# The S5 stage of a four-layer trunk: the four products of the forward turn are added by TensorE in place of VectorE

## The edit

The products of the forward turn are written to `c_sp` in bf16, four planes of them in place of two sums, and `y_chunk` multiplies each by its output weights and adds all in PSUM. The minus of one of them is put in by a `scalar_tensor_tensor`. The sample columns, which needed no turn, move to a tile of their own, `c_ss`, with narrow matmuls of 16 columns. The last state of each row (`c_Xp`, an output) is made by small operations of four elements.

```diff
-    c_sp = at("c_sp", [128, 2, 4, NBS], BF16, offset=w_at[2] + 8192)
+    c_sp = at("c_sp", [128, 4, 4, NB], BF16, offset=w_at[2] + 8192)
+    c_ss = lay("c_ss", [128, 2, 4, NSEQ], BF16)
...
-                        for ri in range(2):
+                        for i4 in range(4):
                             for kk in range(4):
-                                ins = pe.matmul(ps[32 * kk:32 * kk + 32, bk, o:o + n], lhsT=ctw(c, j, ri, kk),
-                                                rhs=c_sp[:, ri, kk, 0:n], start=False, stop=(ri == 1),
+                                ins = pe.matmul(ps[32 * kk:32 * kk + 32, bk, o:o + NB], lhsT=ctw(c, j, i4 // 2, kk),
+                                                rhs=c_sp[:, i4, kk, :], start=False, stop=(i4 == 3),
                                                 tile_position=(0, 32 * kk), skip_group_check=True)
+                        if len(js) == 1:
+                            for ri in range(2):
+                                for kk in range(4):
+                                    ins = pe.matmul(ps[32 * kk:32 * kk + 32, bk, NB:NBS], lhsT=ctw(c, j, ri, kk),
+                                                    rhs=c_ss[:, ri, kk, :], start=False, stop=(ri == 1),
+                                                    tile_position=(0, 32 * kk), skip_group_check=True)
...
                 for ri in range(2):
-                    own(dve.tensor_copy(c_sp[:, ri, :, NB:NBS], c_X0[:, ri, 4 * c:4 * c + 4, :]))
-
-                own(TT(tA, wre, cos, ALU.mult))
-                own(TT(tB, wim, sin, ALU.mult))
-                own.wait()
-                own(TT(c_sp[:, 0, :, 1:NB], c_tA[:, :, 0:NB - 1], c_tB[:, :, 0:NB - 1], ALU.subtract))
-                own(TT(c_Xp[:, 0, 4 * c:4 * c + 4].unsqueeze(2), c_tA[:, :, NB - 1:NB], c_tB[:, :, NB - 1:NB], ALU.subtract))
-                own.wait()
-                own(TT(tA, wre, sin, ALU.mult))
-                own(TT(tB, wim, cos, ALU.mult))
-                own.wait()
-                own(TT(c_Xp[:, 1, 4 * c:4 * c + 4].unsqueeze(2), c_tA[:, :, NB - 1:NB], c_tB[:, :, NB - 1:NB], ALU.add))
-                TT(c_sp[:, 1, :, 1:NB], c_tA[:, :, 0:NB - 1], c_tB[:, :, 0:NB - 1], ALU.add).then_inc(s_sp, 1)
+                    own(dve.tensor_copy(c_ss[:, ri], c_X0[:, ri, 4 * c:4 * c + 4, :]))
+
+                xp = [c_Xp[:, ri, 4 * c:4 * c + 4].unsqueeze(2) for ri in range(2)]
+                a, e, l = slice(0, NB - 1), slice(1, NB), slice(NB - 1, NB)
+                own(TT(xp[0], c_wre[:, :, l], cos[:, :, l], ALU.mult))
+                own(TT(tA[:, :, 0:1], c_wim[:, :, l], sin[:, :, l], ALU.mult))
+                own(TT(xp[1], c_wre[:, :, l], sin[:, :, l], ALU.mult))
+                own(TT(tB[:, :, 0:1], c_wim[:, :, l], cos[:, :, l], ALU.mult))
+                own(TT(c_sp[:, 0, :, e], c_wre[:, :, a], cos[:, :, a], ALU.mult))
+                own(dve.scalar_tensor_tensor(c_sp[:, 1, :, e], c_wim[:, :, a], -1.0, sin[:, :, a], ALU.mult, ALU.mult))
+                own(TT(c_sp[:, 2, :, e], c_wre[:, :, a], sin[:, :, a], ALU.mult))
+                own.wait(own.n - 3)
+                own(TT(xp[0], xp[0], tA[:, :, 0:1], ALU.subtract))
+                own(TT(xp[1], xp[1], tB[:, :, 0:1], ALU.add))
+                TT(c_sp[:, 3, :, e], c_wim[:, :, a], cos[:, :, a], ALU.mult).then_inc(s_sp, 1)
                 own.wait()
```

More of the change, by code:

```diff
@@ L351, in build @@
     c_t1 = at("c_tab1", [128, 2, 4, NB], F32, offset=w_at[2])
-    c_sp = at("c_sp", [128, 2, 4, NBS], BF16, offset=w_at[2] + 8192)
+    c_sp = at("c_sp", [128, 4, 4, NB], BF16, offset=w_at[2] + 8192)
+    c_ss = lay("c_ss", [128, 2, 4, NSEQ], BF16)
+    assert lay.at <= keep_at
     c_Xp = at("c_Xp", [128, 2, 32], F32, offset=keep_at + 2176)
```

## What the kernel has to compute

```python
def s5_block(h, s_re, s_im, ...):
    u = h @ w_in
    ...                                  # ab = exp(lam * dt), bb from b
    bu_re = einsum('blgh,gph->blgp', u_blk, bb_re)
    bu_im = einsum('blgh,gph->blgp', u_blk, bb_im)
    # x[t] = ab * x[t-1] + bu[t], complex, an associative scan over t
    _, _, xs_re, xs_im = lax.associative_scan(comb, (a_re, a_im, bu_re, bu_im), axis=1)
    y = einsum('blgp,ghp->blgh', xs_re, cr) - einsum('blgp,ghp->blgh', xs_im, ci)
    y = y + d_skip * u
    g = gelu(y)
    o_a, o_b = split(g @ w_glu, 2)
    return o_a * sigmoid(o_b), last_state_re, last_state_im
```

## Where the time went without the edit

| | before |
|---|---|
| time, median of 3 runs (us) | 3385.27 (3381.91 to 3388.82) |
| profiled execution, its own time (us) | 3395.98 |
| its span, slowest core, core 6 (us) | 3394.9 |
| spans of the 8 cores (us) | 3364.5 to 3394.9 |
| PE / DVE / ACT busy (us) | 2884.7 / 1532.5 / 1353.5 |
| share of the chain that ended last: PE / DVE / ACT | 70% / 15% / 5% |

### Its profile

One profiled execution on the slowest core, in us unless ns is written; L12 is line 12 of the kernel. 1 busy time (PEld: TensorE's weight loads), 2 busy tenths in 40 slices (PEclk: granted clock), 3 DMA queues, 4 the chain that ended last, 5 costly groups with the idle time before them and its releaser, 6 DMA issues.

```text
span 3394.9 us, 47069 instructions; the slowest of 8 cores (3364.5 to 3394.9 us)
## 1 busy us (share of the span) xinstructions
PE 2884.7 (85%) x17120; PEld 1391.1 (41%) x17120; DVE 1532.5 (45%) x2853; ACT 1353.5 (40%) x2219; POOL 88.9 (3%) x143
## 2 busy tenths in 40 slices
PE   0797989999677669999986578899998988999993
PEld 0443444444233324444443434344444443444442
DVE  0454456732577624765146955322123553212224
ACT  0542543332688643433442111533433534343323
POOL 0000000000000000000000000000000000000000
PEclk9898999999798889999988789999998998999996
DMA  8201322331200531242112391221123004112002
GB/s 136 85 1 29 53 51 65 77 78 25 32 1 1 50 31 25 71 96 53 26 32 110 116 50 16 41 50 26 26 50 69 1 4 75 26 25 51 1 1 103
DMA packets 108432, 157.65 MB, mean 46 GB/s; under 512 B 49760, under 2 KB 51952, under 8 KB 105072
## 3 DMA queue, kind: packets, MB, share of 16 engines
q0 software_dynamic: 48576, 92.54, 17.4%
q1 hardware_dynamic: 59632, 62.09, 7.7%
HBM read 218.25 MB, written 28.88 MB: 73 GB/s over the span
## 4 chain that ended last, share of the span: by engine, by line
PE 70%; DVE 15%; ACT 5%; issue 4%; SPq 3%; DMA 2%; DVEq 0%; ACTq 0%; another core or an unknown queue 0%
PE ps L629 69%; SPq L215 2%; ACT sq L1052 1%; DVE p_tab L1418 1%; DVE xn_all L1397 1%; SPq L545 1%; DMA xin<-xp 1%; PE ps L633 1%; DVE xnTb L1397 1%; DVE xc L1847 1%; DVE c_wre L1956 1%; DVE c_wim L1956 1%; DVE p_tt L1418 1%; DMA y_p<-yo 1%; DMA h_s<-stin 1%
## 5 line engine op out<-in xcount | busy, mean ns | idle before, releaser
L629 PE MATMUL ps<-xn_all,W 128*128 128x512 bf16 (+1 forms) x5120 | 945.6, 344 | 36.6 <-DVE xn_all L1397 33.7
L629 PE MATMUL ps<-hb,W 128*128 128x512 bf16 (+1 forms) x5120 | 936.3, 343 | 31.4 <-DVE x L1405 30.7
L1405 DVE TENSOR_TENSOR x<-ps,x 128x512 f32<-128x512 f32 (+1 forms) x720 | 424.7, 597 | 1050.7 <-PE ps L629 1048.2
L1102 ACT ACTIVATE rl<-ps 128x512 f32<-128x512 f32 (+1 forms) x640 | 332.1, 519 | 1034.1 <-PE ps L629 1032.4
L629 PEld LDWEIGHTS ps<-xn_all,W 128*128 128x128 bf16 x5120 | 436.4, 98 | 531.1 <-issue 55.3
L629 PEld LDWEIGHTS ps<-hb,W 128*128 128x128 bf16 x5120 | 433.3, 98 | 521.9 <-issue 44.6
L1107 ACT ACTIVATE hb<-rl 128x512 bf16<-128x512 f32 (+1 forms) x640 | 355.1, 555 | 60.3 <-ACT rl L1102 1.9
L629 PE MATMUL ps<-xnT,W 128*128 128x512 bf16 (+1 forms) x1280 | 237.0, 349 | 25.7 <-DVE xnT L1710 22.4
L629 PE MATMUL ps<-xnTb,W 128*128 128x512 bf16 (+1 forms) x768 | 181.5, 394 | 39.7 <-DVE xnTb L1397 26.7
L1397 DVE SCALAR_TENSOR_TENSOR xn_all<-x,gffn,rs 128x512 bf16<-128x512 f32 (+1 forms) x160 | 92.9, 653 | 214.2 <-ACT rs L1064 214.2
L629 PE MATMUL ps<-sq,onesb 128*128 128x512 bf16 (+1 forms) x360 | 95.8, 421 | 104.4 <-ACT sq L1052 102.8
(11 more groups left out here) (245 smaller groups left out, 2083.5 us busy)
## 6 DMA issues: line engine op xcount, KB each, us to landing
W<-w_ff POOLq DMA_DIRECT2D x64, 1024.0 KB, 13.9
c_wt<-w_scr SPq DMA_DIRECT2D x8, 1280.0 KB, 7.4
W<-w_in_a POOLq DMA_DIRECT2D x8, 1024.0 KB, 14.4
xin<-xp SPq DMA_DIRECT2D x16, 512.0 KB, 8.9
t_scr<-p_tab SPq DMA_DIRECT2D x8, 1024.0 KB, 4.6
c_tab<-t_scr SPq DMA_DIRECT2D x8, 1024.0 KB, 9.4
y_p<-yo SPq DMA_DIRECT2D x16, 512.0 KB, 2.7
W<-w_out_a POOLq DMA_DIRECT2D x4, 1024.0 KB, 25.1
```

Of the source, the lines that this page charges most:

```text
L629: ins = pe.matmul(out, lhsT=l_, rhs=r_, start=(i == 0), stop=(i == n - 1))
L1102: act.activation(out=rl[:, :w], in_=ps[:, bk, :w], func=AF.Relu).then_inc(a_free, 1)
L1405: dve.tensor_tensor(x[:, oc, t0:t0 + w], ps[:, bk, :w], x[:, oc, t0:t0 + w], ALU.add).then_inc(d_free, 1)
```

## Timing with the edit

The kernel now needs 0.87% more time.

| | before | after |
|---|---|---|
| median of 7 runs (us) | 3386.43 | 3425.46 |
| ratio to before, 95% interval | | 1.0087 (1.0064 to 1.0109) |
| profiled execution, its own time (us) | 3395.98 | 3425.46 |
| its span, slowest core (us) | 3394.9 | 3424.4 |
| spans of the 8 cores (us) | 3364.5 to 3394.9 | 3368.6 to 3424.4 |

The kernel became 0.87% slower, about 3416 us if the ratio is applied to the time before. A second measurement of the same kernel (experiment 5) gave a ratio of 1.0004 (0.9952 to 1.0056). Three of the seven executions ran with a lower TensorE clock on one half of the chip; the ratios and the counts of late executions leave such ones out, the medians do not.

What follows compares the result with a forecast made beforehand. The prediction took the S5 loop of TensorE and weight fetch (21.9 us) as the bound. It summed -0.4, +9, -5, and a last turn of -2.4 and +2.0 to about +4 us: 3389 us, range 3377 to 3398.

Steps and rivals of the forecast that it cites:

- VectorE's turn falls from 20.1 to about 17.8 us: VectorE's loop per S5 chunk: two sums removed save 2.4 us, tiny operations cost some 0.1 us of it.
- The added matmuls cost 2.0 us a chunk, and TensorE with its fetch becomes the bound: S5 chunks: 64 more wide matmuls at 1.6 us and 32 narrow at 0.46 us lengthen the TensorE and DMA loop.
- That loop is then 21.9 us: TensorE and weight fetch per S5 chunk: 19.93 us, with an 8.01 us wait, grows by about 2.0 us.
- 9 us for five turns: Five passes through the S5 chunk loop cost 21.9 in place of 20.1 us each, +9 us.
- The sum ends with the last product of the last chunk: S5 stage's end: slack used up, -5 us; last turn saves 2.4, its products add 2.0; no later term.
- The sum is the same on all cores: S5 stage: one sum of about +4 us, said to be nearer zero on cores with shorter fetches.
- The way to slower, a low clock at double cost: TensorE's clock stays low after idle stretches; added matmuls cost 4 us a chunk, about 3403 us; slower by over 0.2%: 0.30.
- Too narrow a range: Whole kernel's time: 3377 to 3398 us around 3389 us, with chance 0.57 of staying within 0.2%.

Runs made afterwards that it cites:

- experiment 5: The changed kernel, unaltered, measured once more for a second trace and more times: ratio 1.0004 (0.9952 to 1.0056) to the kernel before.
- VectorE's part alone: Changed kernel with TensorE multiplying only two of the four planes and no narrow sample matmuls, S5 state term incomplete: 3368.14 us, ratio 0.9941.

## Afterwards

### Why the prediction missed

The main cause of the measured outcome: the prompt's last S5 state is written to memory in 8,192 pieces of 4 bytes just when the eighth chunk ends, and in the two traces of the changed kernel the second half of them lands 25 to 41 us after its issue. In the kernel before this cost about 1 us of the stage in the median, 7 us on its slowest core, and nothing that the times show. In the changed kernel two things meet it. TensorE's own instructions arrive late, a packet of 16 KB taking up to 8.1 us in place of about 1, so that most cores stall behind the eighth chunk (in one gap up to 12.4 us); and a core that lags behind its neighbour waits for its last weights or table while the neighbour writes (23.7 and 23.9 us in place of about 6 and none). Without the write the changed kernel took 3378.7 us, a ratio of 0.9966 (0.9936 to 0.9996) to before. With it the ratio was 1.0087 (1.0064 to 1.0109) in the first measurement and 1.0004 (0.9952 to 1.0056) in the second: all four executions that count had a core over 3395 us in the first, two of eight in the second. In the one profiled in the first, about half of what its slowest core lost came before the stage, in code that did not change, and has no known cause.

Step by step:

- *VectorE's turn falls from 20.1 to about 17.8 us.* Right: with VectorE's part alone it was 17.57 us, and that kernel was 0.59% faster.
- *The added matmuls cost 2.0 us a chunk, and TensorE with its fetch becomes the bound.* Right in kind and nearly in size: 1.83 us, and VectorE waits 1.8 to 2.8 us in each turn.
- *That loop is then 21.9 us.* Mis-sized: 19.2 us. The wait for weights was taken as 8.01 us from the slowest core, where five of six waits are 7.5 to 8.5 us. On others it is 5.9 us, in the kernel before too (35.4 us for six waits on core 0). The change was charged 9 us for five turns; in truth the chunks became 6 us shorter in the median (193.7 for 199.8 us), not 1 us longer. The terms of the sum also add up to +3.2 us and not to +4, which changes nothing.
- *The sum ends with the last product of the last chunk.* This is the step that failed. Everything behind it was put at nothing, and the last wait for weights at 5.9 us. But the stretch behind the chunks grew by 9 us in the median (109.9 for 100.9), and the last chunk's added products explain next to nothing of it (101.1 us where the write was made of rows of 128 bytes). It comes with the small pieces. Of the 9 us, 5.7 lie between the last chunk's first product with the states and the first dense product, where the rows do not show what is awaited, and 2.7 in the 384 dense products. There the gap sits behind the 21st or the 142nd matmul. With TensorE's matmuls alone added it is there (11.7 us), with VectorE's part alone it is at most 0.3 us, without the write it is not. And on the slowest core the last wait for weights was 23.7 us.
- *The sum is the same on all cores.* It said that shorter fetches would bring it nearer zero, and had nothing on the cores as pairs (0 and 1, 2 and 3, and so on). In the first trace of the changed kernel the slowest core, core 3, took 29.5 us more than the slowest before: it came 15.8 us later to the stage (1788.5 for 1772.7), and lost 14.0 in it (320.6 for 306.6), in spite of faster turns, for one fetch. It was 35 us behind core 2. Core 4, 20 us behind core 5, waited 13.95 us for weights and 23.9 for a table.
- *The way to slower, a low clock at double cost.* Not in the chunks, where sixteen more matmuls cost 0.44 us. Behind them the clock adds to each stall: on core 5 the granted clock was 0.50 for some 4 us after the gap of 5.3 us, the lower of its two levels, 1.2 GHz. The 21 matmuls before that gap, themselves behind a wait of 3.1 us, took 1.8 us longer than at the full clock, and the 363 after it 2.9 us.
- *Too narrow a range.* In the repeated measurement six of eight times stood at 3386 to 3389 us, at the forecast 3389; that is luck, as two errors cancel there: the chunks were 8 us shorter than forecast (193.0 for 201.0) and what lies behind them 12 us longer (114.9 for 102.9, medians of the one trace). The forecast had no place for late executions: 6 of 12 of the changed kernel have a slowest core over 3395 us, and 4 of 35 of the kernel before; none of ten of the changed kernel without the writes, and one of two with the writes in rows.

The profile shows late instructions directly: the changed kernel has six more packets in the queue of instructions, each of 16 KB, and near the gaps of 5.3, 5.7 and 12.4 us shown or named here one of them took 4.65, 8.0 and 5.2 us, where without the writes they take 0.9 to 1.3. TensorE went on 1 to 4 us after the packet had ended; that remainder is not explained. The first such packet behind the write starts 10.6 to 21.4 us after it in the two traces of the changed kernel and 28.6 to 42.3 us after it in the kernel before, which fits that the 192 added instructions a chunk move it into the time of the pieces. The Trainium skill, "Runtime: NRT & Kernel Launch", section "Instruction fetch mechanics", has an engine fetch its instructions over its own DMA queue in 16 KiB blocks of 256 and calls the cost of crossing a block "mostly hidden". The block size agrees with the profile (2.46 MB in 150 packets, and 1,536 added instructions are six blocks), and without the small writes so does the cost; with them under way it was in the open for up to 12.4 us.

How one core slows another is inferred. Core 3's last 128 packets of weights, 10 KB each, took 2.0 us each in the mean, 0.44 at the fetch before, with none of its own small packets under way, while core 2 moved its 8,192; but the two traces are on two clocks, and only the absence of the long wait in the kernels without small pieces ties them together. The Trainium skill, "DMA: Bandwidth & Descriptors", section "Specifications", has the 32 DMA engines of a pair on 16 shared ports into the cores' memory, which would be a way for it; no run here tells which shared part it is.

Still open: what made core 3 late by 15.8 us before the stage, in code that did not change (it happened in the trace with rows of 128 bytes too, to core 2), and so how often executions are late. Long waits of lagging cores were seen in one trace only, so that they make up the late times in general is not shown.

### What to carry to other kernels

Before a change moves work from one engine to another at a stage's end, look at which transfers are in flight there, and count their pieces: 16 KB in 4-byte pieces took 17 to 29 us to land, in rows of 128 bytes 1.4 us. Added instructions on an engine are also added traffic, they shift the moments at which instructions are fetched, and here they stalled where the DMA was crowded, not where they were put. Take a wait for a transfer from all cores before it goes into a sum; the slowest core's rows overstated this one by 2 us in each turn.

### What the runs showed of the hardware

- TensorE stood still for up to 12.4 us with no wait of its own while 8,192 packets of 4 bytes were moved, behind the 21st or the 142nd matmul of a run of 384; with none of these packets, 384 matmuls took 83.04 us without a break on every core, in three traces.
- Without these small packets a packet of 16 KB of instructions behind the eighth chunk took 0.9 to 1.3 us; the first one behind their issue took 2.3 to 8.1 us on the cores of the changed kernel's two traces.
- 1024 KB weight loads issued in that time landed after 24 to 48 us in the changed kernel (medians of the cores), 44 to 46 on four cores of the kernel before, and after 15 to 19 without the writes.
- Sixteen more matmuls of 32 columns by 256, packed four abreast, cost 0.44 us (32 in 1.06 us and 16 in 0.62), where 0.40 had been estimated for them.
- The two cores of a pair (0 and 1, 2 and 3, and so on) entered the stage 15 to 35 us apart in the changed kernel's first trace, 13 to 18 in its second, 19 to 22 in the kernel before, and 3 to 10 in the changed kernel without the writes.
